# Attention stage of a decoder layer: exponentials ahead of the weight copies on ScalarE, second-bank copies on VectorE

## The chip, the cores and the metric

The kernel runs on one core of a Trainium2 chip, as one program. The metric is the device time of one execution in microseconds (us). TensorE multiplies matrices, ScalarE evaluates functions and copies, VectorE does elementwise work and reductions, GpSimd (POOL) and the sync engine issue transfers. The engines run their own instruction streams and wait for each other by semaphores.

## The reference

One decoder layer on 1024 tokens of width 1024. The input projection feeds two groups: a sparse attention with three branches, and a state-space mixer. Their outputs go through one projection, and a two-level mixture of experts follows. The part that matters here is the attention, which works on blocks of 128 queries. In each of the three branches it computes scores, a softmax and a weighted sum of values:

```python
s = jnp.einsum('bqkgd,bnkd->bkgqn', qc, k_cmp)            # compressed keys
p_cmp = masked_softmax(s - slopes * dist, dist >= 0)
o_cmp = jnp.einsum('bkgqn,bnkd->bqkgd', p_cmp, v_cmp)
imp = jnp.einsum('bkgqn,nj->bkqj', p_cmp, ov)             # picks the 8 best blocks of 64 keys
...
o_slc = jnp.einsum('bkgqn,bkqnd->bqkgd', softmax(qc @ ks), vs)   # selected blocks
o_win = jnp.einsum('bkgqs,bskd->bqkgd', softmax(qc @ kw), vw)    # window of 256 keys
o = gc[..., 0:1] * o_cmp + gc[..., 1:2] * o_slc + gc[..., 2:3] * o_win
```

There are 8 query blocks and 2 key heads, each with 4 query heads, so 16 units u (block c = u // 2).

## The kernel before

The stage is the function `attend`. It cuts the 16 units into 96 slots. A slot is a part of one branch of one unit: all four heads on the compressed keys (CMP), two heads on the window (WIN, two slots a unit), or two heads or one head on the selected keys (SEL; two slots a unit for c below 4, four above). The branches of neighbouring units alternate: CMP u+1, WIN u+1 twice, then the SEL slots of unit u. A slot has as many blocks of 128 keys as its branch sees: WIN slots have 6 blocks in all from c = 2 on, a SEL slot with one head has c + 1.

Each slot j goes through this pipeline, written as one loop over j on each engine:

- TensorE, `scores(j)`: the score products into PSUM banks 0 to 3, lines L1064 to L1083.
- VectorE, `maxima(j)`: the negated row maximum, L1230 (and L1234 for CMP).
- ScalarE, `exponentials(j)`: exp of score minus maximum into SBUF, L1169.
- TensorE, `transposes(j)`: the weights are transposed into PSUM bank 4 or 5, four blocks to a bank, L1093. Slots with more than four blocks use two banks; there are 64 such slots.
- `copy_weights(j)`: the transposed weights are copied from the one or two banks to SBUF, L1178, on ScalarE.
- TensorE, `values(j)`: products of the transposed weights with the values into bank 6 or 7, L1109.
- VectorE, `read_values`: divides by the row sum, multiplies by the gate and adds, L1248 to L1264, once per branch of a unit.

The order in the loops is written out by hand. In iteration j TensorE runs `scores(j)`, `values(j - 2)`, `transposes(j - 1)`. ScalarE runs `copy_weights(j - 1)` and then `exponentials(j)`. VectorE runs `maxima(j)`, perhaps `read_values`, and then what belongs to other units: `select` in three steps (L1273 to L1285, the top-8 choice for unit u, from unit 8 on), `queries` (L289, transposes of the queries of a later unit) and `selection_to_rows` (L1289, which waits for a small product on TensorE, L1116). The steps of `select`, one piece of `queries` each and `selection_to_rows` fall into the iterations of CMP and WIN slots and the first ones after them.

`values(j)` waits for the copies of all banks of slot j; `transposes(j)` waits for `exponentials(j)`; `scores(j)` waits for `exponentials(j - 2)`. In the first 19 slots TensorE also has pieces of another product (L1124) between these steps, and ScalarE copies their results (L1188); `scores(19)` waits for the last of these copies.

At the end of the stage ScalarE applies Silu to a large tile (L1198) and loads a function table (L1199). The next stage begins on all engines when every engine has come to the end of this one.

Of the kernel before, what the change touches and what calls it, by code (L numbers as in the profile page):

```python
# [20 lines left out]
ACT = mybir.ActivationFunctionType  # L21
# [3 lines left out]
P = 128  # L25
# [8 lines left out]
BANK = 512  # L34
# [96 lines left out]
class Names:  # L131
# [11 lines left out]
    def sem(self, name):  # L143
        return self.stack.enter_context(self.nc.semaphore(name))
# [766 lines left out]
def cmp_keys(c):  # L911

    return (c * P + P - L_CMP) // CSTR + 1
# [13 lines left out]
def attend(nc, N, M, A, C, out):  # L927

    sem = N.sem
    ps, ident, identb, Q, qn = M["ps"], M["ident"], M["identb"], M["Q"], M["qn"]  # L930
# [14 lines left out]
    def weightsT(j):  # L945
        return uT[:, 6 + j % 2, 0:S // 2] if j < first_wide else uT[:, 2 + j % 2, :]
# [15 lines left out]
    wT_full = sem("weights_transposed")  # L962
    wT_done = [sem("weightsT_copied_first"), sem("weightsT_copied_second")]
    pv_done, o_read = sem("slot_values_done"), sem("values_read")
# [10 lines left out]
    J = len(slots)  # L975
# [5 lines left out]
    def blocks_of(j):  # L981

        gi, br, u, heads = slots[j]
        c = u // NG
        n = cmp_keys(c) if br == CMP else P
        return [(i, h, b, n) for i, h in enumerate(heads) for b in range(len(key_blocks(br, c)))]

    def banks_of(j):
        blocks = blocks_of(j)
        return [blocks[i:i + 4] for i in range(0, len(blocks), 4)]  # L990

    banks_before = [0]
# [4 lines left out]
    bank_uses, weights_use, sel_use = [], [], {}  # L997
# [12 lines left out]
    for u in range(2, U):  # L1010
        j = first_slot[WIN, u - 1]
# [8 lines left out]
    for j in range(first_wide):  # L1020
        n = n_pieces * (j + 1) // first_wide - done
# [7 lines left out]
    with nc.Block() as block:  # L1029
        @block.sync  # L1030
        def _(sp):
            for u in range(U):
                if u + 4 < U:
                    sp.wait_ge(scores_full, last_slot[SEL, u] + 1)
                    load_alibi(sp, M, C, u + 4)
# [107 lines left out]
        @block.scalar  # L1143
        def _(act):
            o = Order(act, ord_act)
            nc.scalar.activation(M["sg"].rearrange("p (c n) -> p c n", c=NT), M["gate_dt"][:, :, 0:NGATE], ACT.Exp,
                                 scale=-1.0).then_inc(gates_exp, 1)

            def exponentials(j):
                gi, br, u, heads = slots[j]  # L1150
                c = u // NG
                n = cmp_keys(c) if br == CMP else len(key_blocks(br, c)) * P
                act.wait_ge(max_ready, j + 1)
                if j >= 2:

                    act.wait_ge(wT_full, banks_before[j - 1])
                if j == first_wide:
                    act.wait_ge(z_full, NT - Z_HEAD)
                for i, h in enumerate(heads):
                    b0 = 2 * (j % 2)  # L1160
                    if br == CMP:
                        src = ps[:, b0, h * 64:h * 64 + n]
                    elif one_bank(br, c):
                        src = ps[:, b0, i * n:(i + 1) * n]
                    elif len(heads) == 2:
                        src = ps[:, b0 + i, 0:n]
                    else:
                        src = ps[:, b0:b0 + 2, :].rearrange("p b n -> p (b n)")[:, 0:n]
                    last = nc.scalar.activation(weights(j)[:, i * n:(i + 1) * n], src, ACT.Exp, bias=neg[:, br, h:h + 1])  # L1169
                last.then_inc(exp_done, 1)  # L1170

            def copy_weights(j):
                if j >= 2:
                    act.wait_ge(pv_done, j - 1)
                for k, blocks in enumerate(banks_of(j)):
                    act.wait_ge(wT_full, banks_before[j] + k + 1)
                    n, w, use = blocks[0][3], len(blocks) * P, banks_before[j] + k
                    nc.scalar.activation(weightsT(j)[0:n, k * BANK:k * BANK + w], ps[0:n, 4 + weights_use[use] % 2, 0:w],  # L1178
                                         ACT.Copy).then_inc(wT_done[k], 1)

            for j in range(J + 1):
                if j >= 1:
                    copy_weights(j - 1)
                if j < J:
                    exponentials(j)
                for c in z_copy_at.get(j, ()):
                    act.wait_ge(z_full, c - Z_HEAD + 1)
                    nc.scalar.activation(z[:, c, :], ps[:, 1 + 2 * (c % 2), :], ACT.Copy).then_inc(z_copied, 1)  # L1188
                if j < J:
                    if j == last_slot[SEL, 3]:  # L1190

                        act.wait_ge(dt_sem, 2)
                        o.mark(nc.scalar.activation(head_rows[:, 1, :], head_rows[:, 1, :], ACT.Exp))
                        o.done(nc.scalar.activation(flat(0), flat(6), ACT.Exp, scale=-1.0))
                        nc.scalar.activation(flat(0), flat(0), ACT.Ln, bias=1.0).then_inc(dt_sem, 1)
            act.wait_ge(z_copied, NT - Z_HEAD)
            zs = z[:, Z_HEAD - 1:NT, :]
            nc.scalar.activation(zs, zs, ACT.Silu)  # L1198
            nc.scalar.preload_act_table_set("natural_log_exp_and_others")  # L1199

        @block.vector
        def _(dve):
# [14 lines left out]
            def maxima(j):  # L1217
                gi, br, u, heads = slots[j]
                c = u // NG
                dve.wait_ge(scores_full, j + 1)  # L1220
                h0, b0 = heads[0], 2 * (j % 2)
                if br == CMP:
                    src = ps[:, b0, 0:4 * 64].rearrange("p (h n) -> p h n", h=GQ)[:, :, 0:cmp_keys(c)]
                elif one_bank(br, c):
                    src = ps[:, b0, 0:2 * len(key_blocks(br, c)) * P].rearrange("p (h n) -> p h n", h=2)
                elif len(heads) == 2:
                    src = ps[:, b0:b0 + 2, 0:len(key_blocks(br, c)) * P]
                else:
                    src = ps[:, b0:b0 + 2, :].rearrange("p b n -> p (b n)")[:, 0:(c + 1) * P].unsqueeze(1)
                ins = nc.vector.tensor_reduce(neg[:, br, h0:h0 + len(heads)], src, AX.X, ALU.max, negate=True)  # L1230
                if br == CMP:

                    o.done(ins)
                    ins = nc.vector.tensor_scalar(neg[:, br, :], neg[:, br, :], 1.0e20, None, ALU.min)  # L1234
                ins.then_inc(max_ready, 1)

            def read_values(gi):

# [54 lines left out]
            for j in range(J + 2):  # L1293
                if j < J:
                    maxima(j)
                if j == 0:
                    gates()
                if j >= 2 and (j == J + 1 or slots[j - 2][0] != slots[j - 1][0]):
                    gi, br, u, heads = slots[j - 2]
                    read_values(gi)  # L1300
                    if (br, u) == (SEL, 2):

                        o.done(nc.vector.tensor_tensor(part(0), M["gate_dt"][:, :, NGATE:],
                                                       head_rows[:, 0, :].unsqueeze(1).broadcast_to([P, NT, SH]), ALU.add))
                        nc.vector.tensor_scalar(flat(1), flat(0), 0.0, None, ALU.max).then_inc(dt_sem, 1)
                        dve.wait_ge(dt_sem, 1)
                        nc.vector.scalar_tensor_tensor(flat(6), flat(1), 2.0, flat(0), ALU.mult, ALU.subtract)\
                            .then_inc(dt_sem, 1)
                    if (br, u) == (SEL, 4):

                        dve.wait_ge(dt_sem, 3)
                        nc.vector.tensor_tensor(flat(0), flat(0), flat(1), ALU.add).then_inc(dt_sem, 1)
                        dve.wait_ge(dt_sem, 4)
                        nc.vector.tensor_scalar(flat(6), flat(0), -1.0, None, ALU.mult).then_inc(dt_sem, 1)
                        dve.wait_ge(dt_sem, 5)
                        nc.vector.tensor_tensor(part(1), part(6), head_rows[:, 1, :].unsqueeze(1).broadcast_to([P, NT, SH]),
                                                ALU.mult).then_inc(dt_sem, 1)
                if j in select_at:
                    select(*select_at[j])
                if j in queries_at:  # L1320
                    queries(*queries_at[j])
                if j in sel_at:
                    selection_to_rows(sel_at[j])
# [1050 lines left out]
```

## Time and profile before

| | us |
|---|---|
| median of 3 runs | 1157.41 |
| lowest, highest | 1155.79, 1157.94 |
| the profiled execution's own time | 1157.41 |
| its span, first to last instruction | 1155.7 |
| TensorE busy in the span | 1096.7 (95%) |
| VectorE busy | 655.9 (57%) |
| ScalarE busy | 321.8 (28%) |

The attention stage runs from about 306 us to 650 us of the span. Busy time tells how long an engine had an instruction in work. What an engine waited for, and for how long, is told by the view of waits. A timeline shows one instruction, or some merged ones, in each row, so that the end of one and the start of the next can be compared across engines. The queue for weight loads of TensorE (PEld) shows best when a group of products could begin.

### The profile page before, as it was taken

What the parts mean: (1) busy time and instruction counts of PE and PEld (TensorE: products, weight loads), DVE (VectorE), ACT (ScalarE), POOL (GpSimd) and SP (SyncE); (2) the same over time, 40 slices, a digit from 0 to 9 for tenths busy, and PEclk for the clock granted to TensorE, in tenths of its full rate; (3) what the DMA queues carried; (4) which work ended last, traced back from release to release, by engine and by line L of the source; (5) the groups of instructions that cost most, each with busy time, mean ns of one, the idle gap of its engine ahead of it and who ended that gap; (6) DMA issues with size and microseconds to landing.
All of it is one profiled execution on the core that took longest, in us unless ns stands there. A gap on an engine that the chain in (4) does not pass through costs nothing. (4 is left out here: it accounts for less than half of the span.)

```text
span 1155.7 us, 14742 instructions
## 1 busy us (share of the span) xinstructions
PE 1096.7 (95%) x4873; PEld 663.8 (57%) x4874; DVE 655.9 (57%) x1479; ACT 321.8 (28%) x798; POOL 157.8 (14%) x193
## 2 busy tenths in 40 slices
PE   6999999999999999999999789999957999999995
PEld 3544574445566878888777687555533444444442
DVE  2421224333354666765664299445378788887883
ACT  3311121111233545445444555323210000000000
POOL 0020211300000000000000070000003232333332
PEclk9999999999999999999999999999977999999998
DMA  6310041101000000000000430522417888899332
GB/s 239 113 42 0 1 110 54 37 26 64 1 3 2 4 3 3 3 3 3 1 1 1 165 127 14 188 103 109 170 68 270 273 300 294 314 381 345 127 100 84
DMA packets 74177, 119.79 MB, mean 104 GB/s; under 512 B 14368, under 2 KB 53376, under 8 KB 74120
## 3 DMA queue, kind: packets, MB, share of 16 engines
q1 hardware_dynamic: 63032, 88.08, 22.5%
q0 software_dynamic: 11088, 30.95, 7.7%
q8 instruction: 36, 0.59, 0.2%
q14 instruction: 21, 0.17, 0.0%
HBM read 105.90 MB, written 21.50 MB: 110 GB/s over the span
## 5 line engine op out<-in xcount | busy, mean ns | idle before, releaser
L1554 DVE STREAM_TRANSPOSE big_w<-big_w 32x256 f32<-32x256 f32 x400 | 174.3, 436 | 25.1 <-DMA big_w<-hn_dram,misc 18.6
L1722 PE MATMUL ps<-ring_gate_up,big_w 128*128 (+1 forms) x400 | 182.8, 601 | 3.8 <-DVE big_w L1554 3.7
L511 PE MATMUL ps<-big_w,big_u 128*128 128x512 f32 (+1 forms) x448 | 174.9, 545 | 0.0
L1230 DVE TENSOR_REDUCE big_w<-ps 128x2 f32<-128x768 f32 (+15 forms) x96 | 78.2, 815 | 107.9 <-PE ps L1083 88.4
L511 PEld LDWEIGHTS ps<-big_w,big_u 128*128 128x128 f32 x448 | 84.2, 192 | 76.2 <-issue 70.2
L1722 PEld LDWEIGHTS ps<-ring_gate_up,big_w 128*128 128x128 f32 x400 | 75.1, 193 | 89.7 <-issue 89.7
L1178 ACT ACTIVATE big_u<-ps 128x512 f32<-128x512 f32 (+7 forms) x160 | 75.6, 514 | 176.4 <-PE ps L1093 176.4
L1078 PE MATMUL ps<-ring_down,misc 97*128 97x512 f32 (+3 forms) x320 | 119.1, 481 | 2.0 <-ACT ring_gate_up L1188 2.0
L1109 PEld LDWEIGHTS ps<-ring_down,big_u 128*128 128x128 f32 x912 | 109.2, 192 | 16.6 <-issue 12.3
L1109 PE MATMUL ps<-ring_down,big_u 128*128 128x65 f32 x912 | 114.5, 275 | 1.8 <-ACT big_u L1178 1.8
L1978 PE MATMUL ps<-big_w,big_u 128*128 128x512 f32 x256 | 114.7, 595 | 0.9 <-ACT big_u L2120 0.9
L1169 ACT ACTIVATE big_u<-ps,big_w 128x384 f32<-128x384 f32 (+15 forms) x192 | 89.7, 527 | 5.4 <-DVE big_w L1230 4.0
L1732 PE MATMUL ps<-ring_down,big_w 128*128 x200 | 90.0, 593 | 0.6 <-ACT big_w L1771 0.6
L1978 PEld LDWEIGHTS ps<-big_w,big_u 128*128 128x128 f32 x256 | 46.7, 190 | 50.3 <-issue 50.3
L1093 PE MATMUL ps<-ident,big_u 128*128 128x128 f32 (+7 forms) x520 | 73.6, 275 | 0.0
L1732 PEld LDWEIGHTS ps<-ring_down,big_w 128*128 128x128 f32 x200 | 38.0, 190 | 48.1 <-issue 48.1
L1078 PEld LDWEIGHTS ps<-ring_down,misc 97*128 97x128 f32 x320 | 50.8, 190 | 22.0 <-issue 18.1
L1093 PEld LDWEIGHTS ps<-ident,big_u 128*128 128x128 f32 (+7 forms) x520 | 58.5, 143 | 8.2 <-issue 7.0
L1771 ACT ACTIVATE big_w<-ps 128x256 f32<-128x256 f32 x25 | 9.6, 383 | 168.6 <-PE ps L1708 168.6
L1371 POOL MEMSET big_u<- 128x512 f32 x1 | 0.5, 529 | 374.4 <-POOLq L1029 374.4
L289 DVE STREAM_TRANSPOSE misc<-ring_gate_up 32x128 f32<-32x128 f32 x128 | 38.5, 301 | 3.0 <-DVE ring_down L1258 0.2
L811 DVE TENSOR_REDUCE small<-ring_gate_up 128x2 f32<-128x128 f32 x16 | 4.6, 286 | 62.5 <-ACT ring_gate_up L648 42.5
(348 smaller groups left out, 1304.6 us busy)
## 6 DMA issues: line engine op xcount, KB each, us to landing
ring_gate_up<-in_w_gate SPq DMA_DIRECT2D x16, 1024.0 KB, 8.7
ring_gate_up<-in_w_up SPq DMA_DIRECT2D x16, 1024.0 KB, 12.1
ring_down<-in_w_down SPq DMA_DIRECT2D x16, 1024.0 KB, 14.2
misc<-in_x SPq DMA_DIRECT2D x16, 512.0 KB, 3.8
big_w<-in_w_in SPq DMA_DIRECT2D x6, 1024.0 KB, 7.7
big_w<-in_w_out SPq DMA_DIRECT2D x8, 512.0 KB, 6.8
hn_dram<-big_u SPq DMA_DIRECT2D x8, 512.0 KB, 2.9
out<-ring_gate_up SPq DMA_DIRECT2D x8, 512.0 KB, 3.9
```

What stands on the lines that cost most here:

```text
L289: last = nc.vector.transpose(dst[j * 32:(j + 1) * 32, :, i * 32:(i + 1) * 32], src[i * 32:(i + 1) * 32, :, j * 32:(j + 1) * 32])
L511: last = nc.tensor.matmul(ps[:, b, 0:width], uT[:, k, c * P:(c + 1) * P], wbuf[:, n % 2, k, 0:width], start=(k == 0), stop=(k == KD - 1))
L1078: last = nc.tensor.matmul(o, lhsT, keys[br][0:KR, g, s0:s0 + n], start=True, stop=not (diag or far))
L1093: last = nc.tensor.transpose(ps[0:n, bank, i * P:(i + 1) * P], weights(j)[:, at:at + n], ident[:, :])
L1109: last = nc.tensor.matmul(ps[:, 6 + gi % 2, h * w:(h + 1) * w], weightsT(j)[0:n, i * P:(i + 1) * P], v, start=(b == 0), stop=(b == nb - 1))
L1169: last = nc.scalar.activation(weights(j)[:, i * n:(i + 1) * n], src, ACT.Exp, bias=neg[:, br, h:h + 1])
L1178: nc.scalar.activation(weightsT(j)[0:n, k * BANK:k * BANK + w], ps[0:n, 4 + weights_use[use] % 2, 0:w], ACT.Copy).then_inc(wT_done[k], 1)
L1230: ins = nc.vector.tensor_reduce(neg[:, br, h0:h0 + len(heads)], src, AX.X, ALU.max, negate=True)
L1554: last = nc.vector.transpose(dst[j * 32:(j + 1) * 32, :, i * 32:(i + 1) * 32], src[i * 32:(i + 1) * 32, :, j * 32:(j + 1) * 32])
L1722: last = nc.tensor.matmul(ps[:, 2 + b, :], xT[:, b, k, :], ring_gu[:, bass.ds(at + k * 2 * D_EXP, BANK)], start=(k == 0), stop=(k == KD - 1))
L1732: last = nc.tensor.matmul(ps[:, 4 + 2 * b + half, :], hT[:, b, f, :], ring_d[:, bass.ds(at + f * D + half * BANK, BANK)], start=(f == 0), ...
L1978: last = nc.tensor.matmul(ps[:, 2 + half, :], catT[c % 2][:, k, :], w_out[:, k, half * BANK:(half + 1) * BANK], start=(k == 0), stop=(k == ...
```

## The change

ScalarE's loop runs `exponentials(j)` before `copy_weights(j - 1)`, and its `copy_weights` copies only the first bank. VectorE gets a `copy_weights` of its own for the second bank of the 64 slots that have two; it stands in iteration j behind `maxima(j)` and `read_values`, ahead of `select`, `queries` and `selection_to_rows`, and works on slot j - 1. The semaphores are those of before, one for each bank.

```diff
@@ scalar
             def copy_weights(j):
                 if j >= 2:
                     act.wait_ge(pv_done, j - 1)
-                for k, blocks in enumerate(banks_of(j)):
-                    act.wait_ge(wT_full, banks_before[j] + k + 1)
-                    n, w, use = blocks[0][3], len(blocks) * P, banks_before[j] + k
-                    nc.scalar.activation(weightsT(j)[0:n, k * BANK:k * BANK + w], ps[0:n, 4 + weights_use[use] % 2, 0:w],
-                                         ACT.Copy).then_inc(wT_done[k], 1)
+                blocks = banks_of(j)[0]
+                act.wait_ge(wT_full, banks_before[j] + 1)
+                n, w, use = blocks[0][3], len(blocks) * P, banks_before[j]
+                nc.scalar.activation(weightsT(j)[0:n, 0:w], ps[0:n, 4 + weights_use[use] % 2, 0:w], ACT.Copy)\
+                    .then_inc(wT_done[0], 1)
 
             for j in range(J + 1):
+                if j < J:
+                    exponentials(j)
                 if j >= 1:
                     copy_weights(j - 1)
-                if j < J:
-                    exponentials(j)
@@ vector
+            def copy_weights(j):
+
+                if len(banks_of(j)) < 2:
+                    return
+                if j >= 2:
+                    dve.wait_ge(pv_done, j - 1)
+                dve.wait_ge(wT_full, banks_before[j] + 2)
+                w, use = len(banks_of(j)[1]) * P, banks_before[j] + 1
+                nc.vector.tensor_copy(weightsT(j)[:, BANK:BANK + w], ps[:, 4 + weights_use[use] % 2, 0:w])\
+                    .then_inc(wT_done[1], 1)
...
+                if 1 <= j <= J:
+                    copy_weights(j - 1)
                 if j in select_at:
                     select(*select_at[j])
```

ScalarE's instructions of slots 78 to 81 (CMP and twice WIN of unit 14, then the first SEL slot of unit 13). L1169 is the exponential, L1178 a weight copy. Before:

```order
L1169 ACTIVATE big_u<-ps,big_w 128x63 x4
L1178 ACTIVATE big_u<-ps 63x512
L1169 ACTIVATE big_u<-ps,big_w 128x384 x2
L1178 ACTIVATE big_u<-ps 128x512
L1178 ACTIVATE big_u<-ps 128x256
L1169 ACTIVATE big_u<-ps,big_w 128x384 x2
L1178 ACTIVATE big_u<-ps 128x512
L1178 ACTIVATE big_u<-ps 128x256
L1169 ACTIVATE big_u<-ps,big_w 128x896
```

The same place now:

```order
L1169 ACTIVATE big_u<-ps,big_w 128x63 x4
L1178 ACTIVATE big_u<-ps 128x512
L1169 ACTIVATE big_u<-ps,big_w 128x384 x2
L1178 ACTIVATE big_u<-ps 63x512
L1169 ACTIVATE big_u<-ps,big_w 128x384 x2
L1178 ACTIVATE big_u<-ps 128x512
L1169 ACTIVATE big_u<-ps,big_w 128x896
L1178 ACTIVATE big_u<-ps 128x512
```

The copy of a slot's first bank has moved behind the exponential of the slot after it, and the 128x256 copies are gone from this engine.

VectorE's instructions in iterations 80 and 81, from the maximum of slot 80 to that of slot 81. Before (L1248 to L1258 read the CMP values, L1273 to L1276 are the first step of `select`; the query transposes of `queries` are not in these rows):

```order
L1230 TENSOR_REDUCE big_w<-ps 128x2
L1248 TENSOR_SCALAR big_w<-ps 128x4
L1249 RECIPROCAL big_w<-big_w 128x4
L1252 TENSOR_TENSOR big_w<-big_w 128x4
L1256 TENSOR_TENSOR big_w<-ps,big_w 128x64
L1258 TENSOR_TENSOR ring_down<-ps,big_w 128x256
L1273 TENSOR_REDUCE big_w<-big_w 128x16
L1274 TENSOR_TENSOR big_w<-big_w 128x16
L1275 TENSOR_TENSOR big_w<-big_w 128x16
L1276 TENSOR_TENSOR big_w<-big_w 128x256
L1230 TENSOR_REDUCE big_w<-ps 128x1
```

Now (the lines of the old code have moved by 11):

```order
L1230 TENSOR_REDUCE big_w<-ps 128x2
L1259 TENSOR_SCALAR big_w<-ps 128x4
L1260 RECIPROCAL big_w<-big_w 128x4
L1263 TENSOR_TENSOR big_w<-big_w 128x4
L1267 TENSOR_TENSOR big_w<-ps,big_w 128x64
L1269 TENSOR_TENSOR ring_down<-ps,big_w 128x256
L1245 COPY big_u<-ps 128x256
L1284 TENSOR_REDUCE big_w<-big_w 128x16
L1285 TENSOR_TENSOR big_w<-big_w 128x16
L1286 TENSOR_TENSOR big_w<-big_w 128x16
L1287 TENSOR_TENSOR big_w<-big_w 128x256
L1230 TENSOR_REDUCE big_w<-ps 128x1
```

One copy (L1245) has come in between the values and the selection.

## Rows read from the trace of the kernel before

**Rows 1.** Stretches: us, busy PE, PEld, DVE, ACT, POOL, granted clock, DMA.
```profile
430.00:547.00 117.00, 117.00 (x853) 95.65 (x852) 77.18 (x199) 58.84 (x129) 0.00 (x0) 1.00 0.01 3
...
640.00:648.00 8.00, 6.09 (x52) 5.53 (x51) 0.09 (x1) 5.39 (x7) 0.00 (x0) 1.00 0.00 0
```

**Rows 2.** Waits of TensorE from 306 to 649 us: total, times, longest.
```profile
PE ps L1078 <- ACT ring_gate_up L1188: 2.0, 1, 2.0
PE ps L1109 <- ACT big_u L1178: 1.8, 2, 0.9
PE ps L1116 <- ACT big_u L1178: 0.4, 1, 0.4
```

**Rows 3.** Groups by line and shape: busy us, mean ns, idle before.
```profile
L1178 ACT ACTIVATE big_u<-ps 128x512 f32<-128x512 f32 x84 | 48.8, 596 | 125.2 <-PE ps L1093 125.2
L1178 ACT ACTIVATE big_u<-ps 128x256 f32<-128x256 f32 x44 | 16.7, 379 | 16.8 <-PE ps L1093 16.8
...
L1262 DVE TENSOR_TENSOR big_w<-ps,big_w 128x256 f32<-128x256 f32 x32 | 13.6, 425 | 1.1
...
L2249 DVE COPY big_u<-ps 128x512 f32<-128x512 f32 x1 | 0.7, 690 | 0.7 <-PE ps L1988 0.7
L884 DVE COPY big_w<-ps 63x128 f32<-63x128 f32 x1 | 0.3, 283 | 1.5 <-PE ps L613 1.5
```

**Rows 4.** Timeline at slots 45 and 46 (unit 9): start, duration, instruction.
```profile
463.31 0.96 DVE L1230 TENSOR_REDUCE big_w<-ps 128x2 f32<-128x768 f32 x1
...
464.81 1.05 ACT L1169 ACTIVATE big_u<-ps,big_w 128x384 f32<-128x384 f32 x2
465.09 1.42 PEld L1109 LDWEIGHTS ps<-ring_down,big_u 128*128 128x128 f32 x12
467.94 0.82 DVE L1230 TENSOR_REDUCE big_w<-ps 128x1 f32<-128x640 f32 x1
468.23 1.42 PEld L1109 LDWEIGHTS ps<-ring_down,big_u 128*128 128x128 f32 x12
468.80 0.79 ACT L1169 ACTIVATE big_u<-ps,big_w 128x640 f32<-128x640 f32 x1 [0.74 <-DVE big_w L1230]
```

**Rows 5.** Timeline at slots 80 and 81 (unit 14).
```profile
579.35 0.96 DVE L1230 TENSOR_REDUCE big_w<-ps 128x2 f32<-128x768 f32 x1
580.86 1.05 ACT L1169 ACTIVATE big_u<-ps,big_w 128x384 f32<-128x384 f32 x2
581.56 1.42 PEld L1109 LDWEIGHTS ps<-ring_down,big_u 128*128 128x128 f32 x12 [0.23 <-DVEq L1260]
583.99 1.09 DVE L1230 TENSOR_REDUCE big_w<-ps 128x1 f32<-128x896 f32 x1
585.12 1.01 ACT L1169 ACTIVATE big_u<-ps,big_w 128x896 f32<-128x896 f32 x1 [0.59 <-DVE big_w L1230]
585.13 1.42 PEld L1109 LDWEIGHTS ps<-ring_down,big_u 128*128 128x128 f32 x12 [0.23 <-issue]
```

**Rows 6.** Timeline at slot 20 (unit 4), VectorE and PEld.
```profile
377.11 0.96 DVE L1230 TENSOR_REDUCE big_w<-ps 128x2 f32<-128x768 f32 x1
...
378.59 0.52 PEld L1109 LDWEIGHTS ps<-ring_down,big_u 128*128 128x128 f32 x4 [0.17 <-issue]
```

**Rows 7.** Timeline of ScalarE around slot 18.
```profile
369.74 0.78 ACT L1169 ACTIVATE big_u<-ps,big_w 128x23 f32<-128x23 f32 x4
```

**Rows 8.** Timeline of the stage's end.
```profile
640.93 1.08 ACT L1178 ACTIVATE big_u<-ps 128x512 f32<-128x512 f32 x2 [2.36 <-PE ps L1093]
642.13 1.86 PEld L1109 LDWEIGHTS ps<-ring_down,big_u 128*128 128x128 f32 x16 [1.10 <-ACT big_u L1178]
...
644.67 1.08 ACT L1178 ACTIVATE big_u<-ps 128x512 f32<-128x512 f32 x2 [1.65 <-PE ps L1093]
645.77 1.28 ACT L1198 ACT_TABLE_LOAD   x1
...
650.94 0.53 POOL L1371 MEMSET big_u<- 128x512 f32 x1 [374.38 <-POOLq L1029]
```

## The prediction

> **What bounds the kernel now.** I read the stretches first, for the stage that the change touches. TensorE has an instruction in work for all 117.00 us of the stretch from 430 to 547 us, with the granted clock at 1.00, while VectorE is busy for 77.18 us (66%) and ScalarE for 58.84 (50%) [rows 1]. So this stage is as long as TensorE's work. The view of waits tells what could be won: over the whole stage TensorE waits 4.2 us for another engine, 2.0 of it for ScalarE's copy L1188 ahead of slot 19, 1.8 for the weight copies of the last two slots, 0.4 for one at the last selection product [rows 2]. The third view is the timeline. There the reader is to compare two times: when ScalarE ends the exponential of slot j, and when TensorE starts the values of slot j - 1. Before, the copies of slot j - 1 ran ahead of that exponential, so its lateness harmed nobody: it is needed only at the next transposes. At slot 46 TensorE starts the values of slot 45 at 468.23, and the exponential of slot 46 starts at 468.80, since VectorE finished the maximum only at 468.76 [rows 4]. Behind the change the copy stands after that exponential.
>
> **What is removed and added.** From ScalarE 64 copies of second banks go (36 of 256 columns, 12 of 512, 8 each of 384 and 128). Their time was not on the path, except at the end of the stage. VectorE gets them. A VectorE copy from PSUM took 690 ns for 512 columns, 283 ns for 128 columns of 63 partitions [rows 3]; 256 columns lie between, and I take 0.42 us, as VectorE's other operation on 256 columns of PSUM took 425 ns [rows 3]. ScalarE took 596 and 379 ns for 512 and 256 [rows 3]. So VectorE is no faster, and its new work, 36 x 0.42 + 12 x 0.69 + 8 x 0.55 + 8 x 0.28 = 30 us, fits into its idle time as a sum, though not at every slot. Since the maximum of slot j gates the exponential and so the copy of slot j - 1, whatever VectorE has queued ahead of a maximum (read_values, select, queries, the selection rows) now stands ahead of a copy that TensorE waits for. Queued behind a waiting TensorE are the transposes and the scores of the next slots, for which everyone waits, so each wait lengthens the stage by itself.
>
> **First place, second WIN slot of a unit.** Unit 9, slot 45: maximum ends 463.31 + 0.96 = 464.27, the two exponentials take 1.05 after 0.04 of handing over, to 465.35; the first-bank copy takes 0.6, less 0.05 of overlap, to 465.90; TensorE starts 0.12 after the end of a copy (640.93 + 1.08 = 642.01 against 642.13 [rows 8]), so 466.0. It was ready at 465.09 [rows 4]: a wait of 0.9. Unit 14, slot 80: 580.31, 581.40, 581.95, so 582.05, against 581.56 [rows 5]: 0.5. The pattern repeats in units 9 to 14; longer score products give more room in later ones. I take 2 x 0.9 + 2 x 0.7 + 2 x 0.5 = **4.2 us**. The maximum of this slot comes after the selection rows, on VectorE, which is why unit 8 has no such place.
>
> **Second place, first SEL slot behind the WIN slots.** The maximum there comes behind read_values, select and queries, and now also behind a copy of 256 columns. Unit 9, slot 46: the maximum ended at 468.76, now 0.42 later, 469.18; exponential 0.79 to 470.00; copy to 470.55; TensorE 470.65. It was ready at 468.23, or 469.13 with the 0.9 already lost: 1.5. Unit 14, slot 81: 585.08 + 0.42 = 585.50, 586.55, 587.1, 587.2, against 585.13 + 0.5 = 585.63: 1.6. Units 8 to 14 have it, 7 x 1.53 = **10.7 us**.
>
> **Third place, the slots right after.** VectorE then waits for the delayed values of the second WIN slot (0.3 after their end), reads them (two operations of 425 ns [rows 3] and two small ones, 1.3 us), copies (0.3), runs the last step of select (two such operations and a small one, 1.1) and the maximum (0.82 [rows 4]), and ScalarE its exponential and copy with the handing over (1.5). Where a slot has 5 blocks this chain is about 5.3 us against 4.5 to 4.7 of TensorE's own work: 0.8 a unit with the wait for VectorE's own copy; with 6 blocks 0.2, with 7 nothing, unit 8 0.3. Together 0.3 + 1.6 + 0.4 = **2.3 us**. This is my estimate from the same kind of rows, bounds 0 and 6.
>
> **Units 4 to 7.** No select there, but queries and the first two-bank slots. At slot 20 the maximum ends at 378.07, so TensorE could start at 378.07 + 0.04 + 1.05 + 0.55 + 0.12 = 379.8 against 378.59 [rows 6]: 1.2 us. Some eight further places have 0.1 to 0.3 each. I take **3.0 us** (bounds 1.5 and 4.5).
>
> **Last selection product.** The product for unit 15 waits for the first-bank copy of slot 89, which now follows VectorE's select, the maximum and the exponential of slot 90: **+0.5**.
>
> **Gains.** ScalarE's copy L1188 no longer stands behind the exponential of slot 18, 0.78 us [rows 7]: **-0.8** of the 2.0. In the last two slots nothing is won: the second bank's copy begins about 0.3 earlier on VectorE but takes 690 ns, so it ends when ScalarE's did. The stage however ends with ScalarE's Silu and table load, which begin behind its last copies (644.67 + 1.08 = 645.75, load at 645.77, next stage at 650.94 [rows 8]); with one copy instead of two that comes **0.5** earlier, and VectorE and TensorE have done by then.
>
> **The sum.** 4.2 + 10.7 + 2.3 + 3.0 + 0.5 - 0.8 - 0.5 = 19.4 us. Against the profiled execution's span, 1155.7, that is 1175.1, and its own time of 1157.4, which is also the median, becomes 1176.8. Nothing later takes it back: all later loads are issued after the stage and move with it.
>
> **Bounds.** If VectorE's copies cost nothing, the second place falls to 1.1 (-3) and the third to near 0: 1171.5. If every one of some 35 waits is 0.15 us longer than read, and a 256-column copy takes the 0.69 of the longest, it is 1176.8 + 5.3 + 1.9 = 1184. That gives 1171.5 to 1184 as the forecast's own range.
>
> **Rivals.** *The evacuation is relieved.* The four waits of TensorE [rows 2] all go (4.2 us) and the stage's end comes 0.5 earlier: 1152.7. For it: they all end on ScalarE. The Trainium skill (page "TensorEngine Tiling (Array Packing)", section "PSUM Bottleneck") advises to use both ScalarE and VectorE for emptying PSUM. By that rule the sum would be this rival's, a gain of 4.7 us instead of a loss of 19.4. Against it: elsewhere ScalarE stood idle 125 us ahead of those copies, waiting for the transposes [rows 3], so there is no pressure to relieve, and the copies moved go to the fuller engine. Chance 4%.
>
> *Everything is hidden.* VectorE catches up before each maximum is due, and only -0.8 - 0.5 remain: 1156.1, within 0.2%. Against it: at slots 46 and 81 the exponential began at or after the time at which TensorE was ready for the copy that now follows it [rows 4, 5]. Chance 4%.
>
> *Half the price.* TensorE's delay at the first place would have to give VectorE time, so that only the second place costs, at 1.1 instead of 1.5: 7.7 + 0.5 + 1.5 - 1.3 = 8.4, so 1165.8. For it: in the third place VectorE waits for TensorE, which shows that delays don't simply add. Against: at the second place VectorE's queue is filled from the first maximum on without a wait. Chance 8%.
>
> *The clock falls.* With TensorE waiting over 20 us in this stage, its granted clock could drop from 2.4 to 1.2 GHz for parts of it. Each 40 us of work at the lower level would add up to 40 us; I price one such stretch, half of it stalled on other engines anyway, at 20: 1197. Against it: at the stage's end TensorE was busy only 6.09 of 8 us, with waits of 0.9 us, and the clock stayed at 1.00 [rows 1, 2]; the new waits are 0.1 to 1.6 us, each followed by 3 us of work and more. Chance 4%.
>
> **How the numbers follow.** The forecast has 80%, and the time is its own, 1176.8. The range must hold 80%: 1168 to 1184 holds the forecast's cases and the upper part of the half price. Under 0.2% (2.3 us, about what this measurement can tell) lies only the hidden case: faster 4%, same 4%, slower 92%.
>
> **What would show it.** In the changed kernel's profile TensorE's waits for ScalarE's weight copy should rise from 1.8 us in 2 to some 18 to 20 us in 30 to 40, longest about 1.6, with few for the new VectorE copy; the copy L1188 should be waited for 1.2 instead of 2.0. ScalarE's exponentials should wait for the maximum in most slots, and its copies should no longer wait for the transposes in units 9 to 14's second and third slots. A stage that begins at 306 and ends at 669 to 671 instead of 651 confirms the sum. If TensorE's waits stay under 8 us, the walk at the second place is wrong; if VectorE's new copies are waited for most, the queue is right but the order of ScalarE is not what costs; if the granted clock leaves 1.00, the price is not in the waits.

## The result and the profile after

The changed kernel takes 1175.23 us (median of 3 executions, 1174.79 to 1177.73) against 1157.41 before. The ratio is 1.0162, with a 95% interval from 1.0144 to 1.018. The profiled execution has a span of 1172.1 us, 16.4 more than before.

The stretch that answers to [rows 1] shows the stage's new state. The columns are the stretch, its length, busy time and count of PE, PEld, DVE, ACT and POOL, granted clock, DMA.

```profile
430.00:560.00 130.00, 120.73 (x858) 95.81 (x857) 90.72 (x233) 52.24 (x100) 0.00 (x0) 1.00 0.01 3
```

TensorE had work for all of 117 us there; now it lacks 9.27 of 130 us. The clock stays at 1.00. The waits of the stage (306 to 669 us; total, times, longest), which answer to [rows 2]:

```profile
ACT big_u L1169 <- DVE big_w L1230: 164.2, 80, 3.7
...
PE ps L1109 <- DVE big_u L1245: 8.6, 14, 1.0
...
PE ps L1109 <- ACT big_u L1178: 7.7, 7, 1.1
...
PE ps L1078 <- ACT ring_gate_up L1188: 1.3, 1, 1.3
PE ps L1116 <- ACT big_u L1178: 0.6, 1, 0.6
```

In the kernel before it was the copies of ScalarE that waited, for the transposes, and hardly the exponentials (306 to 649 us):

```profile
ACT big_u L1178 <- PE ps L1093: 176.4, 96, 3.4
...
ACT big_u L1169 <- DVE big_w L1230: 4.0, 6, 0.7
```

The reader is to see two things. ScalarE's exponentials now wait 164 us for the maxima, 80 times, and the copies stand behind them. And TensorE waits 16.3 us ahead of value products (L1109), where it waited 1.8. About half of that is for VectorE's new copy, half for ScalarE's.

Slots 45 and 46 of unit 9, the place of [rows 4]:

```profile
468.48 0.96 DVE L1230 TENSOR_REDUCE big_w<-ps 128x2 f32<-128x768 f32 x1
...
469.47 1.05 ACT L1169 ACTIVATE big_u<-ps,big_w 128x384 f32<-128x384 f32 x2 [3.21 <-DVE big_w L1230]
...
470.42 0.60 ACT L1178 ACTIVATE big_u<-ps 128x512 f32<-128x512 f32 x1
470.72 0.42 DVE L1245 COPY big_u<-ps 128x256 f32<-128x256 f32 x1 [0.21 <-DVE ring_down L1269]
...
471.26 1.41 PEld L1109 LDWEIGHTS ps<-ring_down,big_u 128*128 128x128 f32 x12 [1.00 <-DVEq L1271]
...
472.22 1.25 DVE L289 STREAM_TRANSPOSE misc<-ring_gate_up 32x128 f32<-32x128 f32 x4
473.50 0.82 DVE L1230 TENSOR_REDUCE big_w<-ps 128x1 f32<-128x640 f32 x1
...
474.36 0.80 ACT L1169 ACTIVATE big_u<-ps,big_w 128x640 f32<-128x640 f32 x1 [3.35 <-DVE big_w L1230]
...
475.05 0.59 ACT L1178 ACTIVATE big_u<-ps 128x512 f32<-128x512 f32 x1
...
475.69 1.42 PEld L1109 LDWEIGHTS ps<-ring_down,big_u 128*128 128x128 f32 x12 [1.31 <-ACT big_u L1178]
```

The whole mechanism is in the last four rows. VectorE ends the maximum of slot 46 at 474.32, ScalarE takes the exponential and only then the copy of slot 45, which ends at 475.64, and TensorE starts slot 45's values 0.05 later. The start of these values moved from 468.23 to 475.69, by 7.46 us; the values just before moved from 465.09 to 471.26, by 6.17. The difference, 1.29 us, is what this place costs. Read so for every slot, the shifts add up to this, with what the prediction had (each row is rounded by itself):

| | predicted | measured |
|---|---|---|
| slot 0 | | -0.2 |
| wait for L1188 ahead of slot 19 | -0.8 | -0.7 |
| units 4 to 7 | +3.0 | +4.3 |
| first place, units 9 to 14 | +4.2 | +4.7 |
| second place, units 8 to 14 | +10.7 | +9.2 |
| third place | +2.3 | +1.2 |
| last selection product | +0.5 | +0.2 |
| slots 94 and 95 | 0 | +0.1 |
| start of the last values | | +18.9 |
| from there to the next stage | -0.5 | -0.5 |
| next stage begins | +19.4 | +18.4 |

The end, which answers to [rows 8]:

```profile
663.55 0.60 ACT L1178 ACTIVATE big_u<-ps 128x512 f32<-128x512 f32 x1 [3.20 <-PE ps L1093]
664.00 0.69 DVE L1245 COPY big_u<-ps 128x512 f32<-128x512 f32 x1 [3.10 <-PE ps L1093]
664.17 1.28 ACT L1198 ACT_TABLE_LOAD   x1
664.80 1.86 PEld L1109 LDWEIGHTS ps<-ring_down,big_u 128*128 128x128 f32 x16 [1.15 <-ACT big_u L1178]
...
669.34 0.53 POOL L1384 MEMSET big_u<- 128x512 f32 x1 [392.82 <-POOLq L1029]
```

VectorE's copy takes its 0.69 us, and TensorE starts slot 95's values 0.05 us later after the transposes than before. ScalarE comes to its table load 0.5 us sooner, and with it the next stage, at 669.34 instead of 650.94.

Of these 18.4 us the span shows 16.4. The other 2 us come from the clock in later stages, whose code is unchanged, at two places. At the start of the next stage the changed kernel loses 1.0. First a stretch of before, then two of after:

```profile
651.00:655.00 4.00, 4.00 (x21) 3.91 (x22) 0.87 (x5) 0.55 (x3) 0.47 (x1) 0.59 0.75 251
```

```profile
669.00:672.00 3.00, 2.62 (x13) 2.65 (x14) 0.86 (x5) 0.62 (x4) 0.53 (x1) 0.50 0.49 124
672.00:676.00 4.00, 3.88 (x21) 3.45 (x20) 0.00 (x0) 0.10 (x2) 0.00 (x0) 0.66 1.02 413
```

The granted clock came back to 1.00 later in the changed kernel's profile, and the shift of the weight loads grows from 18.4 to 19.4 us by 656 us of the old span. Where the experts begin it gains 2.9. Stretches there, first of before, then of after:

```profile
884.00:886.00 2.00, 2.00 (x3) 0.97 (x4) 1.95 (x6) 0.00 (x0) 1.17 (x2) 0.50 1.11 374
886.00:888.00 2.00, 2.00 (x3) 0.74 (x3) 1.94 (x5) 0.00 (x0) 1.03 (x1) 0.50 1.01 389
```

```profile
892.00:896.00 4.00, 4.00 (x8) 1.64 (x7) 3.55 (x14) 0.85 (x2) 1.58 (x3) 0.50 0.24 95
...
903.00:905.00 2.00, 1.78 (x4) 0.87 (x5) 1.95 (x5) 0.00 (x0) 1.06 (x2) 1.00 1.10 360
```

Before, the granted clock fell to 0.50 (1.2 GHz) for the second group of products, 3 matmuls in 2 us; in the changed kernel's profile it was at 0.50 ahead of and in the first group and at 1.00 (2.4 GHz) in the second, 4 matmuls in 1.78 us. The shift of the weight loads falls from 19.4 to 16.8 us between 884 and 889 us of the old span and ends at 16.4. These are two profiles of one execution each; the mean clock differs between executions of one kernel too, as told at the end.

### The profile page after: what moved, and what is told of

It is laid out like the page before. It is cut to its first block and busy times, and to the rows that moved or that the text cites. A ratio compares the mean times of both kernels' runs of the same rounds, so it can differ in the third digit from the quotient of the medians.

```text
span 1172.1 us, 14795 instructions
## 1 busy us (share of the span) xinstructions
PE 1100.9 (94%) x4873; PEld 663.2 (57%) x4874; DVE 684.3 (58%) x1543; ACT 306.6 (26%) x734; POOL 157.8 (13%) x193
## 5 line engine op out<-in xcount | busy, mean ns | idle before, releaser
L1169 ACT ACTIVATE big_u<-ps,big_w 128x384 f32<-128x384 f32 (+15 forms) x192 | 90.2, 523 | 182.4 <-DVE big_w L1230 164.2
L1109 PE MATMUL ps<-ring_down,big_u 128*128 128x65 f32 x912 | 115.4, 275 | 16.8 <-DVE big_u L1245 8.6
L1109 PEld LDWEIGHTS ps<-ring_down,big_u 128*128 128x128 f32 x912 | 109.1, 192 | 36.7 <-ACT big_u L1178 15.1
L1178 ACT ACTIVATE big_u<-ps 128x512 f32<-128x512 f32 (+9 forms) x96 | 55.3, 576 | 33.3 <-PE ps L1093 32.5
L1245 DVE COPY big_u<-ps 128x256 f32<-128x256 f32 (+3 forms) x64 | 30.3, 473 | 43.1 <-PE ps L1093 40.1
```

Source lines behind the costliest of these rows:

```text
L1109: last = nc.tensor.matmul(ps[:, 6 + gi % 2, h * w:(h + 1) * w], weightsT(j)[0:n, i * P:(i + 1) * P], v, start=(b == 0), stop=(b == nb - 1))
L1178: nc.scalar.activation(weightsT(j)[0:n, 0:w], ps[0:n, 4 + weights_use[use] % 2, 0:w], ACT.Copy)\
L1245: nc.vector.tensor_copy(weightsT(j)[:, BANK:BANK + w], ps[:, 4 + weights_use[use] % 2, 0:w])\
```

## The experiments

**The order alone.**

```diff
--- before
             for j in range(J + 1):
+                if j < J:
+                    exponentials(j)
                 if j >= 1:
                     copy_weights(j - 1)
-                if j < J:
-                    exponentials(j)
```

> The kernel before with only ScalarE's order changed: the exponentials of slot j ahead of the weight copies of slot j - 1, and ScalarE still copies both banks. Theory (late maximum): the copy of slot j - 1 now waits for the maximum of slot j, so nearly the whole loss is here. The first place of units 9 to 14 should cost about 0.9 to 0.6 as in the changed kernel or a little more (the second bank's copy of 0.33 follows on the same engine), the second place about 1.3 - 0.42 + 0.33 = 1.2. Stage longer by 16 to 20 us, execution 1173 to 1178. Rival (VectorE's copies are the cost: 690 ns, and behind read_values): with no copy on VectorE the loss goes but for what TensorE waited for ScalarE in the changed profile, 7.7 + 0.6 us less the 2.2 of before: 1163 to 1165.

Measured: 1175.01 us (median of 4 executions, 1172.94 to 1190.18), the kernel before on this chip 1155.9; ratio 1.0178, 1.0087 to 1.027. TensorE's wait for the copies in the stage, and the stretches around 381 us:

```profile
PE ps L1109 <- ACT big_u L1178: 16.5, 21, 1.3
```

```profile
377.00:381.00 4.00, 2.69 (x22) 2.29 (x20) 2.88 (x10) 2.58 (x6) 0.00 (x0) 0.98 0.00 0
381.00:384.00 3.00, 3.00 (x13) 2.27 (x11) 0.28 (x1) 0.94 (x3) 0.00 (x0) 0.50 0.00 0
```

With no copy on VectorE TensorE waits as long as in the changed kernel, all of it now for ScalarE. The last values start 18.8 us later than before; about 1.4 of that belong to the stretch at half the clock (slots 20 and 21 lose 1.62 here and 0.22 in the changed kernel). The first place costs 1.1, 0.9 and 0.7 in pairs of units, the second 1.10 to 1.22. The rival that the copies on VectorE are the whole cost gave 1163 to 1165, and has fallen. The interval on the time is wide, as one of the four executions took 1190.18 us at a mean clock of 0.967; the shifts in the stage say it more sharply.

**The split alone.**

```diff
--- after
             for j in range(J + 1):
-                if j < J:
-                    exponentials(j)
                 if j >= 1:
                     copy_weights(j - 1)
+                if j < J:
+                    exponentials(j)
```

> The changed kernel with ScalarE's order of before: first-bank copy of slot j - 1, then the exponentials of slot j; VectorE copies the second banks as in the changed kernel. Theory (late maximum passed on by the order): the first-bank copies are early again; what remains is VectorE's own copy, late where VectorE's queue is late: at the first place of units 9 to 14 the copy stands behind the late maximum and read_values (0.5 to 0.9 us each, 4.2 together), at the second behind the late maximum (0.4 each, 3), in units 4 to 7 some 2. Stage longer by 8 to 11 us, execution 1166 to 1169. Rival (VectorE's copies are the whole cost): 1173 to 1176, as the changed kernel. Rival (the split is free and only the order costs): within 1 us of 1157.

Measured: 1167.5 us (10 executions) against 1155.9; ratio 1.0095, 1.0067 to 1.0122. TensorE's wait for VectorE's copies, and stretches at 458 us:

```profile
PE ps L1109 <- DVE big_u L1245: 9.3, 16, 1.0
```

```profile
458.50:462.00 3.50, 3.50 (x16) 3.01 (x16) 0.66 (x1) 1.33 (x5) 0.00 (x0) 0.51 0.00 0
462.00:466.00 4.00, 4.00 (x30) 3.11 (x29) 1.83 (x6) 0.45 (x1) 0.00 (x0) 1.00 0.00 0
```

The last values start 12.7 us late, of which 1.65 fall on slot 42, in the stretch at half the clock, so some 11 us belong to the split (11.6 counted from slot 0, which starts 0.6 early in this profile). The first place costs what it costs in the changed kernel (1.0, 0.8 and 0.6 in pairs of units), the second nothing in unit 8 and 0.2 to 0.4 in the others. Units 4 to 7 cost 3.3, of which 1.2 at slot 19. So both halves of the change lose time, and they don't add: 17.4 for the order and some 11 for the split, but 18.9 together. At the first place the two copies are late at the same time, and TensorE waits once, for the later one.

**Less in VectorE's queue ahead of the late maxima.** The query transposes of units 11 to 15 move to iterations where VectorE is idle:

```diff
--- after
     for u in range(2, U):
-        j = first_slot[WIN, u - 1]
+        j = first_slot[WIN, u - 1] if u < 11 else first_slot[SEL, u - 3] + 2
         queries_at[j], queries_at[j + 1] = (u, 0), (u, 1)
```

> The changed kernel, with the query transposes (two halves of 1.25 us on VectorE) of units 11 to 15 moved from the WIN iterations of the unit before into the third and fourth SEL iteration two groups earlier, where VectorE waits for scores. Theory (late maximum): VectorE reaches the maxima of the first and second place of units 10 to 14 about 1.25 us earlier, so these ten waits, 10.4 us by the shifts of TensorE's value products, fall to 1 to 2 in all; other places stay. Execution 1175.2 - 8.5 to 9.5 = 1166 to 1167. Rival (a fixed price of each copy on VectorE, or of each hand-over between the engines): nothing changes, 1174 to 1176.

Measured: 1163.43 us (10 executions); ratio 1.0056, 1.0032 to 1.008. It is faster than the 1166 to 1167 expected. Of the 11.8 us off the 1175.2, 1.5 lie between the two chips (the kernel before took 1157.41 and 1155.9); the trace shows 10.3, the last values starting 8.7 us later than before instead of 18.9. The ten waits went from 10.4 to 0.3 us in all, where 1 to 2 were expected. Slots 52 and 53 of unit 10, first in the changed kernel, then in this one:

```profile
492.61 0.96 DVE L1230 TENSOR_REDUCE big_w<-ps 128x2 f32<-128x768 f32 x1
...
495.39 1.41 PEld L1109 LDWEIGHTS ps<-ring_down,big_u 128*128 128x128 f32 x12 [1.01 <-DVEq L1271]
...
496.35 1.25 DVE L289 STREAM_TRANSPOSE misc<-ring_gate_up 32x128 f32<-32x128 f32 x4
497.63 0.82 DVE L1230 TENSOR_REDUCE big_w<-ps 128x1 f32<-128x640 f32 x1
...
499.83 1.41 PEld L1109 LDWEIGHTS ps<-ring_down,big_u 128*128 128x128 f32 x12 [1.31 <-ACT big_u L1178]
```

```profile
491.46 0.96 DVE L1230 TENSOR_REDUCE big_w<-ps 128x2 f32<-128x768 f32 x1 [0.33 <-PE ps L1083]
...
494.43 1.42 PEld L1109 LDWEIGHTS ps<-ring_down,big_u 128*128 128x128 f32 x12 [0.24 <-issue]
495.28 0.82 DVE L1230 TENSOR_REDUCE big_w<-ps 128x1 f32<-128x640 f32 x1
...
497.56 1.42 PEld L1109 LDWEIGHTS ps<-ring_down,big_u 128*128 128x128 f32 x12
```

From one group of values to the next TensorE needs 4.44 us in the first and 3.13 in the second; between the two starts of [rows 4] it was 3.14. The copies, their engines and their order are the same in both; only the 1.25 us of L289 are gone from ahead of the maximum. The price of these places was not in the hand-over between engines nor in the copies themselves. Of the 8.7 us that this kernel still loses, 7.6 lie ahead of unit 10, where nothing was moved.

**The same move without the change**, as a control: `queries_at` as above, in the kernel before.

> Control: the kernel before with the same move of the query transposes. Theory: in the old order TensorE bounds these iterations and the lateness of a maximum reaches nobody, so the stage keeps its length: 1156 to 1158. Rival: VectorE's queue bounded the old kernel too, then this is 3 us or more faster.

Measured: 1157.9 us (10 executions); ratio 1.0011, 0.998 to 1.0041. The last values start 0.5 us earlier, nearly all of it at slot 0, ahead of all that was moved. In the old order these late maxima cost nothing.

**TensorE's own wait.** The kernel before, with the last copy of L1188 (`copy_z` holds its old code) ahead of the weight copy and the exponentials in one iteration:

```diff
             for j in range(J + 1):
+                if j == first_wide - 1:
+                    copy_z(j)
                 if j >= 1:
                     copy_weights(j - 1)
                 if j < J:
                     exponentials(j)
-                for c in z_copy_at.get(j, ()):
-                    ...
+                if j != first_wide - 1:
+                    copy_z(j)
```

> The kernel before; ScalarE copies the last z result (L1188) ahead of the copy of slot 17's weights and the exponentials of slot 18, instead of behind both. Theory (TensorE bounds the stage, so only its own waits can be won): the wait of 2.0 us ahead of the scores of slot 19 goes, the copy of slot 17's weights comes no later since it waits for transposes that end after the z product. The value products from slot 17 on come 2.0 to 2.3 us earlier, execution 2 us less, 1154 to 1155. Rival: slot 17's copy is pushed back and the gain is under 1 us.

Measured: 1154.36 us (12 executions), the kernel before on this chip 1157.31; ratio 0.9963, 0.9945 to 0.9982. The values of slot 17 start 1.66 us sooner, less than the 2.0 expected, as 0.3 us of the wait stays. It is faster than the kernel before by 0.4%, of which the trace explains 0.14% (1.66 us); where the rest lies wasn't found. Single executions of the kernel before on this chip spread over 0.9%.

**Copies on VectorE where its queue is empty.** On top of that, for the second bank of slot 94 and both banks of slot 95 (VectorE's `copy_weights` copies the listed banks):

```diff
+    on_vector = ((J - 2, 1), (J - 1, 0), (J - 1, 1))
...
                 for k, blocks in enumerate(banks_of(j)):
+                    if (j, k) in on_vector:
+                        continue
                     act.wait_ge(wT_full, banks_before[j] + k + 1)
...
+                if J - 1 <= j <= J:
+                    dve.wait_ge(pv_done, j - 2)
+                    copy_weights(j - 1)
```

> As z_first, and VectorE copies the second bank of slot 94 and both banks of slot 95, so that ScalarE goes from the exponentials of slot 95 straight to Silu and its table loads. Theory: a moved copy is free where VectorE's queue is empty and no exponential stands behind it. In the last iterations VectorE waits for TensorE, so slot 94's values start when they did, slot 95's 0.2 to 0.3 later (two copies of 0.69 instead of 1.08 in all), ScalarE ends its loads near 647.6 instead of 650.7 us, and VectorE's last values set the end of the stage: 1.0 to 1.4 us earlier. With z_first 3.1 to 3.5 us less in all, 1152.5 to 1153.5. Rival (the copies cost on VectorE wherever they stand, as in the changed kernel): no gain over z_first or a loss.

Measured: 1154.28 us (12 executions); ratio 0.9971, 0.9953 to 0.9988. The end of the stage:

```profile
641.64 1.28 ACT L1207 ACT_TABLE_LOAD   x1
...
643.83 1.29 DVE L1251 COPY big_u<-ps 128x512 f32<-128x512 f32 x2 [2.67 <-PE ps L1094]
645.23 1.86 PEld L1110 LDWEIGHTS ps<-ring_down,big_u 128*128 128x128 f32 x16 [1.31 <-DVE big_u L1251]
...
649.08 0.53 POOL L1391 MEMSET big_u<- 128x512 f32 x1 [373.39 <-POOLq L1030]
```

From the start of the last values to the next stage it is 3.85 us instead of 5.07 (650.94 [rows 8] less 645.87, where the last values started before), and these values start 0.26 later, 0.05 of it at slot 94: 1.0 us gained, as expected. The time of whole executions doesn't show it apart from z_first, and it missed the 1152.5 to 1153.5 expected. The start of the stage cost 1.65 us in this profile for another reason, told below. Both versions are faster than both kernels compared here.

## Why the prediction was right, and where not

The time, 1175.2 against 1176.8 forecast, lies in the range, and the mechanism is in the main the one forecast: a late maximum makes the copies late, and TensorE waits for them. At the first place and at part of those in units 4 to 7 the copy that it waits for is another than forecast. The order alone gives nearly the whole loss, and taking 1.25 us out of VectorE's queue ahead of the maxima takes it back at just those places. Point by point:

- **What bounds the stage** held. Taking work off ScalarE won nothing, as its copies had waited for the transposes. The Trainium skill (page "TensorEngine Tiling (Array Packing)", section "PSUM Bottleneck") advises to use both ScalarE and VectorE for emptying PSUM, where the copies out of PSUM may become the bottleneck. In the middle of this stage they were not it, and the split alone cost 0.95%. At the stage's end, where VectorE was idle and ScalarE's loads set the end, using both engines did gain, 1.0 us.
- **First place**: size right (4.7 for 4.2), reason half wrong. I let ScalarE's copy decide. In the trace VectorE's copy ends last, at 471.14 against 471.02, as read_values stands between it and the maximum. The step that failed is the one that priced only the first-bank copy there. Its consequence, few waits for VectorE's copy, failed too: they were 8.6 us in 14, against 7.7 in 7 for ScalarE's. By my own sign (VectorE's copies waited for most) the order should then not be what costs. That sign was badly chosen: where both copies are late, the view names only the one that ends last, and the order alone cost 17.4 us. The split alone, with the same 1.0, 0.8 and 0.6, shows that VectorE's copy alone is enough for this wait.
- **Second place**: mis-sized, 1.3 instead of 1.5 each. At slot 46 the rows above account for it. TensorE would have been ready at 468.23 + 6.17 = 474.40, and the maximum ended at 474.32, 0.08 early where I had it 0.05 late: TensorE had already lost 1.0 at the first place, not 0.9, and the new copy delayed the maximum by 0.39, not 0.42. The copy ended 0.48 after the exponential, not 0.55, and TensorE started 0.05 after it, not 0.10.
- **Third place**: mis-sized, 1.2 instead of 2.3; the waits are there at units 8 to 12 and fade as forecast.
- **Units 4 to 7**: mis-sized, 4.3 instead of 3.0. Slot 19 costs 1.17 as worked out, but the further places cost up to 0.8 each (slot 29), not up to 0.3. I had walked through only one of them, and only with ScalarE's copy; the split alone costs 3.3 there, so VectorE's copy is enough for most of it.
- **Number of waits**: 21 ahead of value products, with 1.1 at most by TensorE's rows, instead of 30 to 40; their sum, 16.3 us, is under the 18 to 20 forecast.
- **The gains** came as worked out, 0.7 and 0.5.
- **The sum**: the stage is 18.4 us longer, 1.0 less than 19.4; the misses of +1.3, +0.5, -1.5 and -1.1 partly cancel, so it is partly luck that the sum is nearer than its terms. That nothing later takes it back was wrong for the profiled execution by 2 us, through the clock (1.0 lost at the start of the next stage, 2.9 gained where the experts begin).
- **The clock rival** did not happen in the changed kernel's stage (mean granted clock 1.00 from 306 to 669 us). It happened in three of the experiments, for one stretch each, at a price of 1.4, 1.65 and 1.65 us rather than the 20 that I gave it.

What stays open: the single terms of the third place and of the further places of units 4 to 7 weren't read from the rows one by one.

## What to carry to other kernels

In an in-order queue, putting work that a busy engine waits for soon (the copy) behind work that it needs later (the exponential) makes the lateness of the latter's inputs the busy engine's wait, as far as it goes beyond the slack. Compare, slot by slot, the end of the instruction that now stands ahead with the time at which the bounding engine is ready; the sum of busy times tells nothing of it. A copy can be moved to a second engine for nothing where it still ends before the bounding engine is ready for it, as at the end of the stage, where VectorE's queue was empty; that VectorE was only 66% busy on average did not make it so elsewhere.

## What was not expected of the hardware

The granted clock fell to half for some 3 us within this stage in three of the profiles. TensorE had been busy 2.69 of 4.00, 3.85 of 4.50 and 3.50 of 3.50 us ahead of it. The last of these, in z_and_end (no new wait anywhere near):

```profile
311.00:314.50 3.50, 3.50 (x26) 2.71 (x26) 0.93 (x5) 0.90 (x3) 0.00 (x0) 1.00 0.00 0
314.50:318.00 3.50, 3.50 (x13) 2.41 (x13) 0.35 (x2) 0.27 (x2) 0.00 (x0) 0.51 0.00 0
```

TensorE was busy for all 3.50 us ahead of the fall, and did half as many matmuls in the next 3.50, a price of 1.65 us by the shift of the value products. Such stretches lie at other places in each profile, and what brings them on is not shown here. The spread between executions of one kernel goes with the clock: the 23 of the kernel before on the last chip run from 1155.08 us at a mean clock of 0.985 to 1165.96 at 0.975. That the clock makes all of the spread was not tested.
